# A mixer and mixture-of-experts layer: the first expert item prepared from other data, the bias sums added by an accumulating DMA

**Trace summary.** How to read it: one execution, slowest core, us unless ns; L and a number is a source line. 1 busy time by engine, 2 the same in 40 slices (tenths; PEclk the granted TensorE clock), 3 DMA queues, 4 the chain that set the end, 5 groups by cost and what they waited for, 6 DMA issues and landing times.

```text
span 1599.6 us, 29080 instructions
## 1 busy us (share of the span) xinstructions
PE 1460.2 (91%) x10623; PEld 805.0 (50%) x10624; DVE 479.5 (30%) x1235; ACT 424.9 (27%) x664; POOL 304.9 (19%) x194
## 2 busy tenths in 40 slices
PE   5999998999997889988999998999999999789995
PEld 5999886688794333333434343333343433223432
DVE  5296467300224212221222222223222322222221
ACT  4433546322212122121112222122222212121221
POOL 5453164655401110000000000100100000000000
PEclk9999999899996899999999999999999999889998
DMA  7223112222626799999999999999999999999996
GB/s 209 80 79 106 54 54 89 69 92 92 223 77 266 308 350 393 401 400 405 410 385 394 401 385 386 395 398 391 398 399 401 401 396 397 400 398 404 403 400 209
DMA packets 122248, 475.71 MB, mean 297 GB/s; under 512 B 11228, under 2 KB 46568, under 8 KB 89384
## 3 DMA queue, kind: packets, MB, share of 16 engines
q1 hardware_dynamic: 113832, 453.63, 72.2%
q0 software_dynamic: 7344, 21.63, 5.8%
q10 hardware_dynamic: 1040, 0.00, 0.0%
HBM read 458.32 MB, written 19.01 MB: 298 GB/s over the span
## 4 chain that ended last, share of the span: by engine, by line
PE 61%; DMA 22%; DVE 9%; issue 4%; ACT 2%; POOL 1%; POOLq 0%; SPq 0%; ACTq 0%; DVEq 0%
PE bank L1565 20%; DMA ring<-in_w_gate_up 14%; PE bank L1593 10%; PE bank L1272 6%; PE bank L1274 6%; PE bank L1273 6%; DMA y_acc<-work,idx 4%; PE bank L1600 3%; DMA work<-hf_rows,idx_next 3%; PE bank L1578 2%; PE bank L1528 1%; DVE work L1212 1%; PE bank L1534 1%; PE bank L1512 1%; PE bank L1355 1%
## 5 line engine op out<-in xcount | busy, mean ns | idle before, releaser
L1565 PE MATMUL bank<-ring,work 128*32 128x512 f32 (+2 forms) x3968 | 595.0, 603 | 39.7 <-DMA ring<-in_w_gate_up 23.4
L1565 PEld LDWEIGHTS bank<-ring,work 128*32 128x32 f32 (+2 forms) x3968 | 171.7, 119 | 401.5 <-issue 342.7
L1593 PE MATMUL bank<-ring,work 128*32 128x256 f32 (+1 forms) x2160 | 166.2, 455 | 8.1 <-DVE work L1232 8.0
L832 ACT COPY work<-bank 128x512 f32<-128x512 f32 x64 | 37.5, 585 | 488.7 <-PE bank L1565 488.7
L1600 PE MATMUL bank<-ring,work 128*64 128x512 f32 (+1 forms) x544 | 135.9, 606 | 0.0
L1197 DVE COPY sc<-sc 128x2 f32<-128x2 f32 x32 | 5.4, 170 | 429.0 <-POOLq L625 429.0
L1593 PEld LDWEIGHTS bank<-ring,work 128*32 128x32 f32 x2160 | 89.3, 110 | 80.9 <-issue 25.6
L1272 PE MATMUL bank<-buf_s,h_high 128*128 128x256 f32 x384 | 111.9, 291 | 5.3 <-ACT ring L655 2.6
L1273 PE MATMUL bank<-buf_s,h_high 128*128 128x256 f32 x384 | 109.3, 285 | 0.0
L1274 PE MATMUL bank<-buf_s,h_low 128*128 128x256 f32 x384 | 109.2, 284 | 0.0
L589 POOL DMA_INDIRECT work<-hf_rows,idx_next x33 | 31.1, 942 | 390.7 <-issue 229.6
(11 more groups left out here) (290 smaller groups left out, 1963.3 us busy)
## 6 DMA issues: line engine op xcount, KB each, us to landing
ring<-in_w_gate_up SPq DMA_DIRECT2D x256, 1024.0 KB, 19.6
ring<-in_w_down SPq DMA_DIRECT2D x128, 1024.0 KB, 20.6
ring<-in_w_in SPq DMA_DIRECT2D x23, 1024.0 KB, 5.3
work<-in_x SPq DMA_DIRECT2D x8, 512.0 KB, 6.4
ring<-in_w_out SPq DMA_DIRECT2D x4, 1024.0 KB, 5.0
ring<-in_w_branch_b SPq DMA_DIRECT2D x4, 768.0 KB, 4.2
ring<-in_w_branch_a SPq DMA_DIRECT2D x4, 768.0 KB, 4.2
hf_rows<-work SPq DMA_DIRECT2D x5, 512.0 KB, 9.8
```

The source lines that it names most:

```text
L832: ae.copy(gu_tok[:, r, :], bank[:, r, :]).then_inc(gu_out_a, 1)
L1565: ins = pe.matmul(bank[rows, b, :], xgT[:, k, slots], ring[:, k, cols * BW:(cols + 1) * BW], start=(k == 0), stop=(k == KD - 1))
L1593: ins = pe.matmul(y_bank[c * QW:(c + 1) * QW, to:to + n], act[:, j, tile * QW:(tile + 1) * QW], ring[:, s, at + col:at + col + n], start=( ...
```

**Timings so far.**

| | before |
|---|---|
| median of the runs | 1603.19 us (1602.66 to 1604.31) |
| profiled execution, its own time | 1601.26 us |
| span in the profile | 1599.6 us |
| PE busy | 1460.2 us (91%) |
| DVE, ACT, POOL busy | 479.5, 424.9, 304.9 us |
| chain that ended last, by engine | PE 61%, DMA 22%, DVE 9%, issue 4% |
| chain, largest line | PE L1565 (gate and up products) 20% |
| DMA moved | 475.71 MB, mean 297 GB/s |

**Task.**

```python
def moe_block(x, norm2_g, w_router, b_router, w_gate_up, b_gate_up, w_down, b_down):
    hf = rms_norm(x, norm2_g).reshape(T, D)                      # T = 512, D = 1024
    logits = (hf @ w_router + b_router).astype(jnp.float32)      # 32 experts
    top_v, top_e = lax.top_k(logits, TOP_K)                      # TOP_K = 4
    gates = jax.nn.softmax(top_v, axis=-1)
    ...                                                          # rows sorted by expert, blocks of 128
    def expert_rows(args):
        xblk, e = args
        gu = xblk @ w_gate_up[e] + b_gate_up[e]                  # 1024 x 2048
        gate, up = gu[:, :D_EXPERT], gu[:, D_EXPERT:]
        gate = jnp.minimum(gate, SWIGLU_LIMIT)
        up = jnp.clip(up, -SWIGLU_LIMIT, SWIGLU_LIMIT)
        act = (up + 1.0) * (gate * jax.nn.sigmoid(SWIGLU_ALPHA * gate))
        return act @ w_down[e] + b_down[e]                       # 1024 x 1024
    ...
    return x + y                                                 # y: gated sum of the rows of each token
```

**Modification.** Item 0 no longer waits for the table of items. Its list is read from the first expert's column of places, in an order of slots computed from the count (`first_slots`), with `aux[:, :, 0, :]` in place of the copy `aux_now`. It is always gathered and transposed at full width (128 rows). The running sum over experts is one scan instruction in place of five shifted additions, and the exchange that puts the smallest item last is no longer done on the places but by the matrix `swap`, which GpSimd builds and which the matmul of the table takes in place of the identity. The chosen set, the exponentials and the gates are computed on the 32 expert columns rather than on the four choices.

The bias sums take one transpose in place of four, and eight matmuls over four row groups; their result stays in `bsum`. SyncE stores `xs` to `y_acc` without waiting for them, and GpSimd then issues one accumulating DMA of `bsum` (2 MB) into `y_acc`. DVE waits for it ahead of the loop, and GpSimd ahead of the first indirect add.

```diff
-            sp.dma_start(bdn, b_down[0]).then_inc(s_bdn, 16)
+            for t in range(TT):
+                sp.dma_start(bdn[t * E:(t + 1) * E, :], b_down[0]).then_inc(s_bdn, 16)
...
-                sp.wait_ge(bias_added, t + 1)
                 sp.dma_start(y_acc[t * P:(t + 1) * P, :], xs[:, t, :]).then_inc(x1_stored, 16)
             sp.dma_start(y_acc[T:T + P, :], xs[:, 0, :]).then_inc(x1_stored, 16)
...
+            pool.iota(halves, pattern=[[HW, 2], [0, HW]], base=0, channel_multiplier=0,
+                      allow_small_or_imprecise_dtypes=True)
+            pool.iota(minus_e, pattern=[[-1, E]], base=0, channel_multiplier=0,
+                      allow_small_or_imprecise_dtypes=True)
             pool.iota(aux[:, :, :, 0], pattern=[[P, TT], [0, E]], base=1, channel_multiplier=1,
                       allow_small_or_imprecise_dtypes=True).then_inc(consts2, 1)
+            pool.wait_ge(consts2, 1)
+            pool.memset(minus_e[:, 0:1], NEG).then_inc(consts2, 1)
+
+            pool.wait_ge(ends_ready, 1)
+            last, chosen_end = scan[:, 1, 16 + E - 1:16 + E], tiny[:, 8:9]
+            pool.tensor_tensor(swaps[:, 0:1], last, chosen_end, ALU.subtract)
+            pool.tensor_scalar(swaps[:, 1:2], pcol[:, 1:2], -float(T), chosen_end, ALU.add, ALU.is_equal)
+            step(pool.tensor_scalar(swaps[:, 2:3], pcol[:, 1:2], -float(T), last, ALU.add, ALU.is_equal))
+            step(pool.tensor_tensor(swaps[:, 1:2], swaps[:, 1:2], swaps[:, 2:3], ALU.subtract))
+            step(pool.tensor_tensor(swaps[:, 1:2], swaps[:, 1:2], swaps[:, 0:1], ALU.mult))
+            step(pool.tensor_tensor(swaps[:, 1:2], swaps[:, 1:2], pcol[:, 0:1], ALU.add))
+            pool.tensor_scalar(swap, slots_iota[:, 0:64], swaps[:, 1:2], None, ALU.is_equal).then_inc(swap_ready, 1)
+            pool.wait_ge(next_rows, 1)
+            pool.wait_ge(hf_stored, 16 * (TT + 1))
+            pool.sem_inc(gather_turn, 1)
+            pool.indirect_dma_start(xg_tok, None, hf_rows,
+                                    bass.IndirectOffsetOnAxis(ap=idx_next[:, 0:1], axis=0)).then_inc(x_gathered, 16)
+
+            pool.wait_ge(bsum_read, 2 * TT)
+            pool.wait_ge(x1_stored, 16 * (TT + 1))
+            pool.dma_start(y_acc[0:T, :].rearrange("(t p) n -> p t n", p=P), bsum, accum_op=ALU.add).then_inc(bias_added, 16)
             pool.wait_ge(meta_loaded, 1)
             items = pool.value_load(meta_i[0:1, 3 * MI:3 * MI + 1], min_val=E, max_val=E + 15)
 
@@ -590,15 +622,6 @@
                                         bass.IndirectOffsetOnAxis(ap=idx_next[rows, 0:1], axis=0)
                                         ).then_inc(x_gathered, 16)
 
-            cls0 = pool.value_load(meta_i[0:1, 2 * MI:2 * MI + 1], min_val=0, max_val=2)
-            pool.wait_ge(hf_stored, 16 * (TT + 1))
-            pool.wait_ge(next_rows, 1)
-            pool.sem_inc(gather_turn, 1)
-            by_class(pool, cls0, gather)
...
-                pool.wait_ge(bsum_read, t + 1)
-                pool.tensor_tensor(xs[:, t, :], xs[:, t, :], bsum[:, t, :], ALU.add).then_inc(bias_added, 1)
...
                 pool.wait_ge(yrow_ready, i + 2)
-                pool.wait_ge(x1_stored, 16 * (TT + 1))
+                pool.wait_ge(bias_added, 16)
...
-            ae.activation(ge, ge, ACT.Exp).then_inc(topexp, 1)
+            ae.activation(expo, expo, ACT.Exp).then_inc(topexp, 1)
 
             ae.wait_ge(gatesT_t, 1)
-            ae.copy(gatesT, bank[0:E, 7, :]).then_inc(gatesT_e, 1)
-            for t in range(TT):
-                ae.wait_ge(bsum_done, t + 1)
-                b = 2 * (t % 2)
-                ae.copy(bsum[:, t, :], bank[:, b:b + 2, :].rearrange("p a n -> p (a n)")).then_inc(bsum_read, 1)
+            ae.copy(gatesT, bank[:, 7, 0:P]).then_inc(gatesT_e, 1)
+            for b in range(2):
+                for t in range(TT):
+                    ae.wait_ge(bsum_done, TT * b + t + 1)
+                    ae.copy(bsum[:, t, b * BW:(b + 1) * BW], bank[:, t, :]).then_inc(bsum_read, 1)
...
+            def place_rows(n, step_v, src):
+
+                ve.wait_ge(slot_idx, n + 1)
+                ve.tensor_copy(slot_next, src).then_inc(slot_idx_read, 1)
+                ve.wait_ge(slot_idx_read, n + 1)
+                step_v(ve.tensor_scalar(slot_pad, slot_next[:, 0:1], 0.0, pcol[:, 1:2], ALU.is_equal, ALU.mult))
+                step_v(ve.scalar_tensor_tensor(out=row_next, in0=slot_next[:, 0:1], scalar=-1.0, in1=slot_pad,
+                                               op0=ALU.add, op1=ALU.add))
...
-            ve.tensor_tensor(ge, top[:, :, 0:TOPK], top[:, :, 0:1].to_broadcast([P, TT, TOPK]),
-                             ALU.subtract).then_inc(topd, 1)
             step(ins)
+            ve.tensor_tensor(expo, lg, top[:, :, 0:1].to_broadcast([P, TT, E]), ALU.subtract).then_inc(topd, 1)
             step(ve.tensor_copy(topf, topi[:, :, 0:TOPK]))
             step(ve.tensor_tensor(hot, iota_e[:, :].unsqueeze(1).unsqueeze(1).to_broadcast([P, TT, TOPK, E]),
                                   topf.unsqueeze(3).to_broadcast([P, TT, TOPK, E]), ALU.is_equal))
-            ve.tensor_reduce(chosen, hot.rearrange("p t k e -> p t e k"), AX_X, ALU.add).then_inc(chosen_ready, 1)
+            step(ve.tensor_tensor(pair_sum, hot[:, :, 0:2, :], hot[:, :, 2:4, :], ALU.add))
+            ve.tensor_tensor(chosen, pair_sum[:, :, 0, :], pair_sum[:, :, 1, :], ALU.add).then_inc(chosen_ready, 1)
+            ve.wait_ge(chosen_ready, 1)
             ve.wait_ge(topexp, 1)
-            step(ve.tensor_reduce(gsum, ge, AX_X, ALU.add))
+            step(ve.tensor_tensor(masked, expo, chosen, ALU.mult))
+            step(ve.tensor_reduce(gsum, masked, AX_X, ALU.add))
             step(ve.reciprocal(gsum, gsum))
-            step(ve.tensor_tensor(ge, ge, gsum.unsqueeze(2).to_broadcast([P, TT, TOPK]), ALU.mult))
-            step(ve.tensor_tensor(hotg, hot, ge.unsqueeze(3).to_broadcast([P, TT, TOPK, E]), ALU.mult))
-            ve.wait_ge(consts2, 1)
-            ve.tensor_reduce(gates, hotg.rearrange("p t k e -> p t e k"), AX_X, ALU.add).then_inc(gates_ready, 1)
-            ve.wait_ge(gates_ready, 1)
-            step(ve.tensor_copy(aux[:, :, :, 1], gates))
+            ve.wait_ge(consts2, 2)
+            ve.tensor_tensor(aux[:, :, :, 1], masked, gsum.unsqueeze(2).to_broadcast([P, TT, E]),
+                             ALU.mult).then_inc(gates_ready, 1)
 
             ve.wait_ge(place_done, 1)
             places = bank[:, 5, 0:TT * E].rearrange("p (t e) -> p t e", t=TT)
             step(ve.scalar_tensor_tensor(out=posm, in0=places, scalar=1.0, in1=chosen, op0=ALU.add, op1=ALU.mult))
-            ve.tensor_scalar(posm, posm, -1.0, None, ALU.add)
+            step(ve.tensor_scalar(posm, posm, -1.0, None, ALU.add))
             step(ve.tensor_copy(cnt, bank[:, 5, TT * E:TT * E + E]))
+            step(ve.tensor_scalar(tiny[:, 13:14], cnt[:, 0:1], float(HW), -1.0, ALU.is_le, ALU.mult))
+            step(ve.scalar_tensor_tensor(out=first_slots, in0=halves, scalar=tiny[:, 13:14], in1=slots_iota[:, 0:P],
+                                         op0=ALU.mult, op1=ALU.add))
+            for t in range(TT):
+                ins = ve.tensor_scalar(sel[:, t, :], first_slots, posm[:, t, 0:1], None, ALU.is_equal)
+            ins.then_inc(sel_ready, 1)
 
             step(ve.tensor_scalar(nblk, cnt, float(P), 1.0, ALU.is_gt, ALU.add))
             for b in (2, 3):
...
-            step(ve.memset(scan, 0.0))
-            step(ve.tensor_copy(scan[:, 0, 16:16 + E], nblk))
-            for b in range(5):
-                w = 1 << b
-                step(ve.tensor_tensor(scan[:, (b + 1) % 2, 16:16 + E], scan[:, b % 2, 16:16 + E],
-                                      scan[:, b % 2, 16 - w:16 + E - w], ALU.add))
             ends = scan[:, 1, 16:16 + E]
-
-
-            step(ve.scalar_tensor_tensor(out=cmpn, in0=cnt, scalar=-2.0 * E, in1=iota_e[:, :], op0=ALU.mult, op1=ALU.subtract))
-            step(ve.memset(cmpn[:, 0:1], NEG))
-            step(ve.tensor_reduce(tiny[:, 7:8], cmpn, AX_X, ALU.max))
-            step(ve.scalar_tensor_tensor(out=cmpe, in0=cmpn, scalar=tiny[:, 7:8], in1=ends, op0=ALU.is_equal, op1=ALU.mult))
-            step(ve.tensor_reduce(tiny[:, 8:9], cmpe, AX_X, ALU.add))
-            ve.tensor_tensor(tiny[:, 9:10], ends[:, E - 1:E], tiny[:, 8:9], ALU.subtract)
-            ve.tensor_scalar(tiny[:, 10:11], pcol[:, 1:2], -float(T), tiny[:, 8:9], ALU.add, ALU.is_equal)
-            step(ve.tensor_scalar(tiny[:, 11:12], pcol[:, 1:2], -float(T), ends[:, E - 1:E], ALU.add, ALU.is_equal))
-            step(ve.tensor_tensor(tiny[:, 10:11], tiny[:, 10:11], tiny[:, 11:12], ALU.subtract))
-            place = tiny[:, 12:13]
-            step(ve.scalar_tensor_tensor(out=place, in0=tiny[:, 10:11], scalar=tiny[:, 9:10], in1=pcol[:, 0:1],
-                                         op0=ALU.mult, op1=ALU.add))
-
+            step(ve.tensor_tensor_scan(ends, nblk, nblk, 0.0, ALU.add, ALU.bypass))
+
```

(156 more changed lines are left out.)

**Forecast.** Full DMA engines (398 GB/s) bound the expert loop, so only an earlier start counts: products 7.8 us, the first refill 2 us more (up to 10), router operations about 0.5; about 9 us off, 1594.2 us, range 1588 to 1600.5.

**Outcome.** The edit cost 0.51% of the run time.

The changed kernel took 1612.08 us (1609.49 to 1616.4, 5 runs) beside 1603.1 us before (1601.17 to 1604.31, 5 runs), a ratio of 1.0051, 95% interval 1.0034 to 1.0069: slower by 9 us, or 0.5%. The profiled execution after is one of 1616.4 us, 4.3 us above its median.

The account below looks back on a forecast made before the run.

Parts of the forecast that it names:

- Step 1: Ahead of the expert loop: item 0's gather goes out 11 us earlier, its first products start 7.8 us earlier.
- Step 2: Expert loop: its weight streaming is untouched, so the change gains the time by which loop and refills start earlier, about 9 us.
- Step 3: Gap before the refills: the 2 MB accumulating DMA runs mostly there and should land before DVE is needed.
- The rival: Ahead of the loop: slow accumulating DMA collides with refills, DVE selects item 1 some 12 us late, 1607 us; slower 0.06.

Follow-up runs that it names:

- accumulating DMA alone: The kernel before with only the accumulating DMA and DVE's wait for it taken over, item 0 selected after the table; 1619.55 us, ratio 1.0090.

**Why the prediction was wrong.**

**The main cause of the measured outcome.** The accumulating DMA lands 20.2 us after it is issued, and DVE waits for it ahead of the expert loop, so that item 1 is selected too late and TensorE stops for 12.9 us in the middle of item 0. The number that shows it: with that one wait moved inside the loop, to DVE's first write over the bias sums, and nothing else changed, TensorE did not stop, ACT's first read of gate products came 17.2 us earlier after the logits, and the kernel took 1600.23 us instead of 1612.08. With the DMA left out it took 1594.04 us, and with GpSimd's additions back in its place 1593.87 us.

**Step 1, the early selection of item 0: right, and well sized.** The prediction had the first products 7.8 us earlier and about 9 us for all. Counted from the instruction that reads the finished logits, which takes out what the clock did in the mixer, they started 9.2 us earlier, and the kernel with the early selection, and with GpSimd's additions in place of the accumulating DMA, was 10.1 us faster than the one before. The rewritten router operations and bias sums are in that number too. The gather was forecast 11 us earlier and to be slowed by the residual stores that now run ahead of it; it went out 12.3 us earlier, and took 8.5 us from issue to its first use, where it was 5.1. The first refill went out 9.0 us earlier after the logits, where up to 10 was forecast.

**Step 2, that what starts the loop earlier ends the kernel earlier: right.** From the first refill of the ring to the end of the span it was 1069.7 us before, and 1070.4, 1071.5 and 1067.3 us in the three kernels in which TensorE doesn't stop (the wait moved, no accumulating DMA, GpSimd adding). With the stop it was 1088.4 us, and 1077.0, 1079.9 and 1080.7 us with the shorter stops of 2.3, 5.0 and 7.9 us in the three others (stores first, plain store, accumulating DMA alone). The refills wait for ring slots that TensorE frees, the longest such wait in the changed kernel was 24.6 us instead of 8.3, and the DMA engines, which are full in the rest of the loop, stood empty from 546 to 550 us. A late start of item 1 can cost the loop its time though item 0 starts early; the forecast counted only the start.

**Step 3, the one that failed.** "The 2 MB of the accumulating DMA run mostly in the gap before the refills and should land before DVE is needed." Neither held: the DMA went out at 522.07 us of the span, 4.2 us before the first refill, moved the second half of its bytes beside the refills, landed at 542.26, and let DVE start on item 1 12.9 us too late for TensorE. Two reasons, which the runs separate:
- It is issued late. It has to wait until the residual is in DRAM, and the last residual store landed 19.4 us after its issue, behind 4 MB of prefetch and 2 MB of other stores. The prediction counted these stores only as traffic in the gather's way, not as a link in front of the DMA, and had them done about 21 us after the logits; the last landed 25.3 us after them. With the stores issued ahead of the last four prefetches the DMA went out 7.2 us earlier after the logits, and the kernel took 1603.09 us. That the wait itself can't be dropped is stated by the Trainium skill ("DMA: Bandwidth & Descriptors", "Rules for kernel authors", the table entry on any accumulating DMA beside another access of the same bytes): the accumulate reads its destination and writes it later, and one should wait for the earlier DMA's semaphore. No run here tried it without the wait.
- It is slow. The prediction gave it no duration of its own. It took 20.2 us in the changed kernel and 17.4 to 17.6 us in three others; as a plain store the same 2 MB took 10.9 us, with a kernel time of 1602.14 us. While the refills moved next to nothing beside it, it filled the DMA engines (share 1.03 to 1.08) and moved 98 GB/s in its first 2 us and 199 to 223 after that; with the plain store they moved 389 to 410 at such a share. Having used about 6 us for the first half of its bytes, it had to share the engines with the refills for the rest. The Trainium skill ("DMA: Bandwidth & Descriptors", the section on the anatomy of one DMA on the gpsimd path) fits a DMA on that path as 2.0 us plus the bytes over 436 thousand per us. By that, as an estimate, 2 MB take 6.8 us. The traces are above it: 10.9 us for the plain store, of which the last part ran beside refills, and 17.4 to 20.2 us for the accumulating one.

**The rival was named, but its chance was far too small.** The prediction's strongest way to the other side was this mechanism, with item 1 selected some 12 us late and 1607 us; a slower kernel, by any way, was given a chance of 0.06. It laid the lateness to the length of the transfer and to the refills, and not to the late issue. TensorE's stop was 12.9 us. The time was 5 us higher than the rival's. It had no term for the clock after the stop: at a granted clock of 0.50 (1.2 GHz) the slot products took 1.87 us instead of 1.05, and the 72 matmuls behind them, the first third of which ran at that level, 10.46 instead of 7.93, 3.4 us together. The forecast had no duration for this DMA from any row, and so no margin that a row had shown; a chance of 0.06 claimed one.

**What stays open.** The kernel with the wait moved is 6.2 us slower in the median than the one without the DMA, though its trace after the logits is no slower. In the profiled execution the loss lies before the logits, where TensorE's granted clock was 0.50 for part of the last matmuls. No change to the code lies there, and the runs of that kernel spread (1595.19 to 1605.67 us) no wider than those of the kernel before beside it (1600.17 to 1612.08). Whether the transfer has a part in the 6.2 us was not settled.

**What to carry to other kernels.**

When a computation is taken off an engine and given to a DMA, price three things: what the DMA must wait for, its time to landing measured for that kind of DMA, and who waits for its end. 9.3 us of additions on an idle engine were here cheaper than one DMA instruction: behind the additions DVE started on item 1 5.1 us before TensorE reached the slot products, behind the DMA so late that TensorE stopped for 12.9 us. A wait belongs at the first instruction that would overwrite the data, not at the head of the loop; moving it was worth 11.9 us here. And an early start of one item is worth its time only if the next item is ready as early.

**What the runs showed of the hardware.**

- An accumulating DMA into DRAM fills the DMA engines at about half the rate: with next to nothing beside it a share of 1.03 to 1.08 at 199 to 223 GB/s, after 98 GB/s in its first 2 us, against 1.00 at 389 GB/s with the same data stored plainly; 17.4 to 20.2 us against 10.9 to landing. The profile's count of bytes does not show a read of the destination: HBM read is 458.85 MB in the changed kernel and also with GpSimd's additions in the DMA's place.
- A stop of TensorE of only 2.34 us (the kernel with the residual stores first) was followed by matmuls as slow as after one of 12.92 us: 10.42 and 10.46 us for the same 72, against 7.93 without a stop. After stops of 4.95 us (the plain store) and 7.86 us (the accumulating DMA alone) they took 9.25 and 10.82 us, so the loss did not follow the length of the stop. In the first two cases the products before the stop ended at a granted clock of 1.00 (2.4 GHz), and those behind it began at 0.50 (1.2 GHz).
- The five residual stores of 512 KB, issued behind 4 MB of prefetch, took 18.8 us in the median to land, and the last 19.4. Ahead of that prefetch they took 12.5 us in the median, and in the kernel before, where the queues had run empty first, 3.2 us.
